# Moving PSUM evacuations, masks and one wait in the recurrence stage of a fused two-block kernel

## The chip, the cores and the metric

The kernel runs on one core of a Trainium2 chip. It is one program with an instruction stream of its own for each engine: TensorE (PE in the profile, with its weight loads as PEld), VectorE (DVE), ScalarE (ACT), GpSimd (POOL) and SyncE (SP), which issues nearly all transfers. The engines meet only through semaphores. The metric is the time on the device in microseconds (us), the median of three runs.

## The reference, cut to what matters

Two transformer blocks run one after the other on 256 tokens of width 2048, all in float32. The first has an RWKV-7 recurrence beside a pooling mixer, then a feed-forward part with a short convolution; the second has a convolution, a windowed attention and another feed-forward part. The change lies in the first half of the first block:

```python
mod = silu(c) @ w_ada + b_ada                       # six vectors of 2048: "ada"
h = rmsnorm(x, norm1_g) * (1 + sc1) + sh1
p = h @ w_in                                        # r, k, v, three small inputs, pool part
p = p + mu * (token_shift(p) - p)                   # for the RWKV columns
w = -softplus(-(w0 + tanh(xw) @ w2)) - 0.5          # "lora" decay
a = sigmoid(a0 + xa @ a2);  g = sigmoid(xg) @ g2
...
# scan over the tokens, a 64x64 state S for each of 16 heads
S = S * w_t + (S @ a_t) b_t^T + v_t k_t^T
y = S @ r_t
...
z = pool_w[g] @ (mean over the last 2, 4, 8, 16 tokens - u) + pool_b   # pooling mixer
mix = concat([y_rwkv, z * pool_scale]) @ w_out
x = x + gt1 * mix
x = x + gt2 * conv_ffn(rmsnorm(x, norm2_g) * (1 + sc2) + sh2)
```

## The kernel before, in words

Everything is kept transposed: features on the 128 partitions, the 256 tokens along the free axis. The weights come as 519 chunks of 1 MB through a ring of four buffers, `raw`. So that float32 weights go through TensorE exactly enough, each half chunk (128x1024) is split in two: ScalarE writes the high part `whi` (`cut_hi`, line 1278), VectorE the rest, `wlo = raw - whi` (`cut_lo`, line 1734), and TensorE multiplies eight pairs of matmuls for it (lines 630 and 631), each pair with the activations' own high and low parts `act`. A ring buffer is loaded again (line 535) once both `cut_lo` of its chunk are done. The chunks of `w_ada` are used by TensorE straight from `raw` (line 679, `ada_chunk`) and free their buffer when TensorE has used them. SyncE issues all these transfers in one fixed order, so a transfer also waits for all that stand ahead of it.

No planner orders the work: each engine's stream is written out by hand as a loop over steps `n`, and in a step the calls stand in the order in which the engine runs them. An engine that waits for a semaphore holds up all that stands behind it.

The stretch that the change touches has five parts, `segment(s)` for s = 0 to 4:

- Part 0, the opening (`opening()` on TensorE), has steps 2 to 11. Each step multiplies one half chunk of the projection (`full_half`), and between them stand ada chunks and small products: `lora_decay(j)` (line 764, j = 0 and 1 in step 3, then 2 in step 4 and 3 in step 5), `lora_gate` (lines 774 and 775), and `pool_step(j)` (line 1073, two each in steps 10 and 11). `lora_decay(2)` writes the banks of `lora_decay(0)` again and so waits until ScalarE has read these (`lora_out`, four activations of line 1375). ScalarE reads the pool products in `pool_outputs` (line 1467, two activations for each j, signal `pool_out`).
- Parts 1 to 3 have 16 steps and run the recurrence for one group of heads (products, an inversion of small triangular matrices in five levels, then four chunks of 64 tokens) between the quarters of the next projections. A `quarter` is four pairs of matmuls. Step 0 begins with a quarter and then `products_step` (line 795), whose results VectorE multiplies by masks (`masked_products`, line 1940); `turn_step` (lines 811 and 813) transposes the operands and writes into the same banks as the products, so it waits for the masks. In the steps 7 to 11 a chain goes from chunk to chunk: `r_step` (lines 892 and 898) takes the old state, `u_step` (line 915) solves for the updates, `s_step` (lines 926 and 939) makes the new state. The part of the output that comes from the old state lies in the bank into which the next `s_step` writes; ScalarE copies it out (`state_part`, line 1422, into the tensor `t2`, shown as `t` or `t_71`), and `s_step` waits for that. `y_step` (line 939) waits for the last updates, which VectorE copies out in `u_out` (line 1969, `us`).
- Part 4, the last one, does the same for the last group, while the quarters already belong to the output projection, whose first 8 activation tiles are the pool part of `mix`: ScalarE and VectorE split these in `mixed_high` and `mixed_low` (line 2110), four tiles at a time; the first quarter waits for the first four, the second for all eight. A pair of quarters is added to `x` by VectorE (line 2121), which waits for the second of them.

## Time and profile before

| | |
|---|---|
| Time of the kernel, three runs | 2683.87 us (2682.71 to 2685.06) |
| The profiled execution, first to last instruction (no other time of it is given) | 2692.6 us |
| PE busy | 2619.7 us, 97% |
| DVE busy | 1835.1 us, 68% |
| ACT busy | 1277.2 us, 47% |
| POOL busy | 147.2 us, 5% |
| Mean granted clock of PE | 0.991 |
| Share of the DMA engines' time on the weight queue | 55.9% |

The opening runs from about 155 to 230 us, the parts 1 to 3 from there to about 469 us, the last part to about 540 us. An engine's row in a timeline has its start, how long it took (of a merged row, from the first start to the last end), the line, what it wrote from what, the count, and in brackets how long the engine was idle before it and who released it. PE's clock has two levels here, 2.4 GHz (shown as 1.00) and 1.2 GHz (0.50); a mean between them is a stretch that had both.

### The profile page before, as it was taken

How to read it: one execution, taken by the hardware profiler on the slowest of the kernel's cores; microseconds unless marked ns; L12 is line 12 of the kernel's file. 1: busy time of each engine (PE TensorE's matmuls, PEld its weight loads, DVE VectorE, ACT ScalarE, POOL GpSimd, SP SyncE). 2: the span in 40 equal slices, each digit the busy share in tenths (PEclk: the TensorE clock that was granted, in tenths of full speed). 3: DMA queues.
4: the chain of work that ended last, by engine and by line, in shares of the span. 5: the costliest groups of instructions: out<-in, count | busy, mean ns of one | idle time of the engine just before them, and what ended most of it. 6: DMA issues, size and time to landing. Idle time of an engine off the chain costs nothing.

```text
span 2692.6 us, 48237 instructions
## 1 busy us (share of the span) xinstructions
PE 2619.7 (97%) x17788; PEld 2180.2 (81%) x17788; DVE 1835.1 (68%) x2686; ACT 1277.2 (47%) x1800; POOL 147.2 (5%) x148
## 2 busy tenths in 40 slices
PE   5999999999999999999999999999999999999998
PEld 1566666788888888888888888888888888888887
DVE  1465665778777777655567777777688888886554
ACT  2253334355555555444433356555555555554443
POOL 1311100120000000010000000000100000000000
PEclk8999999999999999999999999999999999999999
DMA  9977777345555555555545544455555555555553
GB/s 370 390 294 278 287 308 296 113 151 190 184 184 184 185 186 187 203 196 210 211 172 188 179 164 157 156 175 197 185 186 192 188 187 187 188 189 208 206 194 138
DMA packets 86806, 554.86 MB, mean 206 GB/s; under 512 B 8496, under 2 KB 8624, under 8 KB 24496
## 3 DMA queue, kind: packets, MB, share of 16 engines
q1 hardware_dynamic: 86272, 551.78, 55.9%
q8 instruction: 74, 1.21, 0.2%
q10 hardware_dynamic: 432, 1.64, 0.2%
q14 instruction: 28, 0.23, 0.0%
HBM read 551.29 MB, written 2.10 MB: 206 GB/s over the span
## 4 chain that ended last, share of the span: by engine, by line
PE 86%; DVE 4%; issue 4%; DMA 4%; ACT 1%; DVEq 0%; POOL 0%; SPq 0%; ACTq 0%; POOLq 0%
PE bank L630 38%; PE bank L631 19%; PE banks L630 15%; PE banks L631 8%; DMA raw<-in_stream_dram 4%; PE bank L679 2%; DVE wlo L1734 2%; DVE yb L2408 0%; DVE yb L2411 0%; PE banks L846 0%; PE banks L1211 0%; PE banks L1231 0%; ACT whi L1278 0%; PE banks L865 0%; PE banks L1220 0%
## 5 line engine op out<-in xcount | busy, mean ns | idle before, releaser
L1734 DVE TENSOR_TENSOR wlo<-raw,whi 128x1024 fp32r<-128x1024 f32 x846 | 1028.2, 1225 | 216.1 <-ACT whi L1278 211.6
L1278 ACT ACTIVATE whi<-raw 128x1024 fp32r<-128x1024 f32 x846 | 877.5, 1051 | 460.7 <-PE bank L631 327.9
L630 PE MATMUL bank<-act,whi 128*128 128x512 f32 x2928 | 1052.6, 402 | 4.4 <-ACT mix L1467 3.0
L631 PE MATMUL bank<-act,wlo 128*128 128x256 f32 x2928 | 821.1, 280 | 0.0
L630 PEld LDWEIGHTS bank<-act,whi 128*128 128x128 f32 x2928 | 549.8, 188 | 158.2 <-issue 20.1
L630 PE MATMUL banks<-act,whi 128*128 128x512 f32 x1792 | 636.6, 398 | 7.9 <-DVE act L1784 6.8
L631 PEld LDWEIGHTS bank<-act,wlo 128*128 128x128 f32 x2928 | 553.6, 189 | 0.7 <-issue 0.5
L631 PE MATMUL banks<-act,wlo 128*128 128x256 f32 x1792 | 504.6, 282 | 0.0
L630 PE MATMUL bank<-ff,whi 128*128 128x512 f32 x1408 | 493.3, 393 | 1.2 <-DVE wlo L1734 1.2
L630 PEld LDWEIGHTS banks<-act,whi 128*128 128x128 f32 x1792 | 338.7, 189 | 94.3 <-issue 12.7
L631 PE MATMUL bank<-ff,wlo 128*128 128x256 f32 x1408 | 392.9, 279 | 0.0
L631 PEld LDWEIGHTS banks<-act,wlo 128*128 128x128 f32 x1792 | 341.3, 190 | 0.0
L630 PEld LDWEIGHTS bank<-ff,whi 128*128 128x128 f32 x1408 | 263.8, 187 | 64.9 <-DVE wlo L1734 1.9
L1562 ACT ACTIVATE yb<-joined,par 128x256 f32<-128x256 f32 x176 | 105.7, 602 | 352.8 <-DVE joined L1754 181.5
L631 PEld LDWEIGHTS bank<-ff,wlo 128*128 128x128 f32 x1408 | 263.8, 187 | 0.0
L2168 DVE SCALAR_TENSOR_TENSOR yb<-joined,par,yb 128x255 f32<-128x255 f32 x352 | 169.3, 481 | 24.5 <-DVE yb L2168 0.9
L2458 POOL TENSOR_TENSOR ssq<-ssq,ft 128x256 f32<-128x256 f32 x75 | 71.4, 952 | 1368.0 <-ACT ft L1548 1349.0
L679 PE MATMUL bank<-raw,crep 128*32 128x512 f32 x768 | 106.7, 658 | 29.0 <-DMA raw<-in_stream_dram 29.0
L630 PE MATMUL bank<-gated,whi 128*128 128x512 f32 x256 | 89.7, 393 | 0.4 <-DVE yb L2408 0.4
L679 PEld LDWEIGHTS bank<-raw,crep 128*32 128x32 f32 x768 | 19.1, 113 | 79.7 <-DMA raw<-in_stream_dram 45.1
L1548 ACT ACTIVATE ft<-x 128x256 f32 (+1 forms) x64 | 26.5, 414 | 105.8 <-DVE x L2120 86.2
L2120 DVE TENSOR_TENSOR x<-bank,x 128x256 f32 (+1 forms) x64 | 27.2, 424 | 70.0 <-PE bank L631 68.9
(277 smaller groups left out, 1898.2 us busy)
## 6 DMA issues: line engine op xcount, KB each, us to landing
raw<-in_stream_dram SPq DMA_DIRECT2D x519, 1024.0 KB, 4.8
x<-in_x_dram SPq DMA_DIRECT2D x1, 2048.0 KB, 13.8
lora_w<-in_lora_dram SPq DMA_DIRECT2D x1, 1536.0 KB, 14.3
pool_w<-in_pool_w_dram SPq DMA_DIRECT2D x1, 1024.0 KB, 12.1
out_dram<-x SPq DMA_DIRECT2D x2, 512.0 KB, 2.8
out_dram<-x ACTq DMA_DIRECT2D x2, 512.0 KB, 3.0
catt<-in_att_dram ACTq DMA_DIRECT2D x1, 576.0 KB, 3.4
par<-in_params_dram SPq DMA_DIRECT2D x1, 541.5 KB, 3.7
```

The costliest lines, as they stand in the source:

```text
L630: nc.tensor.matmul(tile_bank(t), wh, flat(pair[:, kt]), start=starts and n == 0, stop=False)
L631: mm = nc.tensor.matmul(small_half(t), wl, pair[:, kt, 0], start=False, stop=stops and last)
L679: mm = nc.tensor.matmul(ada[32 * g:32 * g + 32, :], crep[:, kt], src[:, 512 * g:512 * g + 512], start=kt == 0, stop=kt == KT - 1, tile_pos ...
L1278: nc.scalar.activation(whi[:, k % RING], raw[:, r % RING, 8 * (k % 2):8 * (k % 2) + 8], ACT.Copy)\
L1548: nc.scalar.activation(ft[:, j % 2], one(x, j + 4 * i), ACT.Square).then_inc(sq_ready, 1)
L1562: nc.scalar.activation(yb[:, j], joined[:, j % 2], ACT.Identity, scale=pcol(conv, 3 * j + tap + 12 * i), bias=pcol(bias, j + 4 * i)).then_ ...
L1734: nc.vector.tensor_tensor(wlo[:, k % RING], raw[:, r % RING, 8 * (k % 2):8 * (k % 2) + 8], whi[:, k % RING].bitcast(F32), ALU.subtract).th ...
L2120: return nc.vector.tensor_tensor(dst, half, dst, ALU.add)
L2168: ins = nc.vector.scalar_tensor_tensor(out=yb[:, j, dst], in0=joined[:, j % 2, src], scalar=pcol(conv, 3 * j + tap + 12 * i), in1=yb[:, j, ...
L2458: nc.gpsimd.tensor_tensor(ssq[:], ssq[:], ft[:, q], ALU.add).then_inc(ssq_ready, 1)
```

## The change

Six edits, and each only moves calls or a wait; no operation is added or taken away.

- On TensorE the wait for all eight pool activations moves from the end of the opening into `products_step` of the first group, behind one quarter.
- On ScalarE, in the opening, `lora_decay(j)` stands ahead of `high_parts` and the shifted tile of its step, and the first two of four `pool_outputs` ahead of those of step 11.
- On ScalarE, in all later parts, `state_part` stands ahead of the shifted tile and of `key_norm`.
- On VectorE, in step 11 of the parts 1 to 3, the second of two `cut_lo` goes behind `u_out`.
- On VectorE, in the last part, the masks go between the two `mixed_low`.
- On TensorE, in the last part, `turn_step` goes from behind the second quarter to behind the first.

```diff
@@ products_step(g), TensorE @@
                 hold(prep_done, g + 1)
+                if g == 0:
+                    pe.wait_ge(pool_out, 2 * NPOOL)
...
@@ recurrence_step(n, g), TensorE @@
-                    if (n, part) == (1, 0):
+                    if (n, part) == ((0, 1) if g == NGROUP - 1 else (1, 0)):
                         turn_step(g)
...
@@ behind the opening, TensorE @@
-            pe.wait_ge(pool_out, 2 * NPOOL)
             for s in range(1, SEGMENTS):
                 segment(s)
...
@@ segment(s), ScalarE @@
+                    if s == 0:
+                        for j in LORA_AT.get(n, ()):
+                            lora_decay(j)
+                        if n == 11:
+                            pool_outputs(0)
+                            pool_outputs(1)
                     if n < 16:
                         high_parts(s, n)
                     if s and n == 1:
                         turned_out(g)
                     if s and 2 <= n <= 6:
                         level_new(g, n - 1)
+                    if s and n in (8, 9, 11):
+                        state_part(g, {8: 1, 9: 2, 11: 3}[n])
                     m = tile_at(s, n)
                     if m is not None:
                         shifted_tile(s, m)
...
-                    if s == 0:
-                        for j in LORA_AT.get(n, ()):
-                            lora_decay(j)
...
                     if s == 0 and n == 11:
-                        for j in range(NPOOL):
-                            pool_outputs(j)
-                    if s and n in (8, 9, 11):
-                        state_part(g, {8: 1, 9: 2, 11: 3}[n])
+                        pool_outputs(2)
+                        pool_outputs(3)
...
@@ recurrence(n, g), VectorE @@
-                if n == 0:
+                if n == 0 and g < NGROUP - 1:
                     masked_products(g)
...
@@ segment(s), VectorE @@
                     if last and n == 0:
                         mixed_low(NR, 4, 0)
+                        masked_products(s - 1)
                         mixed_low(NR + 4, 4, 4)
...
-                        for more in (2, 3) if paired and h % 2 == 0 else () if paired else (2,):
+                        for more in () if paired and h % 2 else (2,) if not paired or n == 11 else (2, 3):
...
                     if s:
                         recurrence(n, s - 1)
+                    if 0 < s < SEGMENTS - 1 and n == 11:
+                        cut_lo(2 * FIRST_CHUNK["wkv"] + wkv_half(s, h) + 3)
```

On ScalarE, at the end of the opening (steps 9 to 11): `mix<-banks` are the eight pool activations, `vraw` two shifted tiles, `whi` the cuts, `ada_row` a copy behind the opening. Before:

```order
L1278 ACTIVATE whi<-raw 128x1024 x2
L1392 ACTIVATE vraw<-joined,om_mu 128x256
L1278 ACTIVATE whi<-raw 128x1024 x2
L1392 ACTIVATE vraw<-joined,om_mu 128x256
L1467 ACTIVATE mix<-banks,pbs,par 128x256 x8
L1344 ACTIVATE ada_row<-bank 128x512
```

And now:

```order
L1279 ACTIVATE whi<-raw 128x1024 x2
L1393 ACTIVATE vraw<-joined,om_mu 128x256
L1279 ACTIVATE whi<-raw 128x1024
L1468 ACTIVATE mix<-banks,pbs,par 128x256 x4
L1279 ACTIVATE whi<-raw 128x1024
L1393 ACTIVATE vraw<-joined,om_mu 128x256
L1468 ACTIVATE mix<-banks,pbs,par 128x256 x4
L1345 ACTIVATE ada_row<-bank 128x512
```

Four of the eight now stand ahead of the last cut of the opening and of the tile behind it; the other four stay where they were.

On ScalarE, in the steps 8 and 9 of part 1 (the parts 2 and 3 read the same): `t_71<-banks` are the copies of `state_part`, `rraw` the shifted tiles, and the table load with `small` is `key_norm`. Before:

```order
L1278 ACTIVATE whi<-raw 128x1024 x2
L1392 ACTIVATE rraw<-joined,om_mu 128x256
L1453 ACT_TABLE_LOAD
L1453 ACTIVATE small<-bank 128x8
L1422 ACTIVATE t_71<-banks 128x2x64 x2
L1392 ACTIVATE rraw<-joined,om_mu 128x256
```

And now:

```order
L1279 ACTIVATE whi<-raw 128x1024 x2
L1423 ACTIVATE t_71<-banks 128x2x64
L1393 ACTIVATE rraw<-joined,om_mu 128x256
L1454 ACT_TABLE_LOAD
L1454 ACTIVATE small<-bank 128x8
L1423 ACTIVATE t_71<-banks 128x2x64
L1393 ACTIVATE rraw<-joined,om_mu 128x256
```

The first of the two copies has passed the tile, the table load and the small activation.

On VectorE, at the start of the last part: `act<-mix` are the two `mixed_low`, `nb` the masks, `x<-bank` the sum of the first output tile, `tinv` the start of the inversion. Before:

```order
L2110 TENSOR_TENSOR act<-mix,act 128x4x256 x2
L1734 TENSOR_TENSOR wlo<-raw,whi 128x1024
L1940 TENSOR_TENSOR nb<-banks,cw 128x512 x4
L1734 TENSOR_TENSOR wlo<-raw,whi 128x1024
L2121 SCALAR_TENSOR_TENSOR x<-bank,mod,x 128x256 x2
L1952 TENSOR_TENSOR tinv<-bm,cw 128x256
```

And now:

```order
L2117 TENSOR_TENSOR act<-mix,act 128x4x256
L1944 TENSOR_TENSOR nb<-banks,cw 128x512 x4
L2117 TENSOR_TENSOR act<-mix,act 128x4x256
L1738 TENSOR_TENSOR wlo<-raw,whi 128x1024 x2
L2128 SCALAR_TENSOR_TENSOR x<-bank,mod,x 128x256 x2
L1956 TENSOR_TENSOR tinv<-bm,cw 128x256
```

The masks have passed one `mixed_low` and one cut; what stands ahead of the sum `x<-bank` is the same work in another order.

## Rows read from the trace of the kernel before

**Rows 1.** Waits of PE, 150 to 600 us (engine, line, released by: total, times, longest).

```profile
PE banks L926 <- ACT t L1422: 4.7, 3, 1.6
PE banks L764 <- ACT aa L1375: 3.6, 1, 3.6
PE bank L630 <- ACT mix L1467: 3.0, 1, 3.0
PE banks L939 <- DVE us L1969: 2.5, 3, 0.8
```

**Rows 2.** Windows: busy us (count) of PE, PEld, DVE, ACT, POOL, then PEclk, DMA.

```profile
170.00:175.00 5.00, 3.27 (x24) 1.07 (x28) 4.60 (x9) 5.00 (x14) 0.00 (x0) 0.71 1.01 426
...
230.00:235.00 5.00, 4.67 (x68) 3.95 (x72) 1.76 (x2) 1.70 (x3) 0.00 (x0) 0.66 0.55 202
```

**Rows 3.** Timeline of PE in the opening, decays (L764) and ada chunks (L679).

```profile
162.17 1.96 PE L764 MATMUL banks<-lora_x,lora_w 64*64 64x256 f32 x32
...
171.73 1.72 PE L764 MATMUL banks<-lora_x,lora_w 64*64 64x256 f32 x16 [3.58 <-ACT aa L1375]
173.38 2.93 PE L679 MATMUL bank<-raw,crep 128*32 128x512 f32 x16
...
186.63 1.92 PE L679 MATMUL bank<-raw,crep 128*32 128x512 f32 x16
```

**Rows 4.** Timeline of ACT in the opening, the cut of step 3.

```profile
168.78 1.06 ACT L1278 ACTIVATE whi<-raw 128x1024 fp32r<-128x1024 f32 x1 [6.00 <-DMA raw<-in_stream_dram]
```

**Rows 5.** DMA issue at 164.9 us (step 4's later ada chunk): KB, us to landing.

```profile
raw<-in_stream_dram SPq DMA_DIRECT2D x1, 1024.0 KB, 8.8
```

**Rows 6.** DMA issue at 176.9 us (step 6's later ada chunk).

```profile
raw<-in_stream_dram SPq DMA_DIRECT2D x1, 1024.0 KB, 10.4
```

**Rows 7.** Timeline of PE at the start of part 1: quarter, products.

```profile
230.32 0.80 PE L630 MATMUL bank<-act,whi 128*128 128x512 f32 x1 [3.04 <-ACT mix L1467]
...
233.18 2.11 PE L795 MATMUL banks<-ar,bk 64*64 64x128 f32 x64
```

**Rows 8.** Timeline of ACT, the last cut of the opening and the pool activations.

```profile
225.18 1.06 ACT L1278 ACTIVATE whi<-raw 128x1024 fp32r<-128x1024 f32 x1 [12.40 <-DMA raw<-in_stream_dram]
...
226.54 3.73 ACT L1467 ACTIVATE mix<-banks,pbs,par 128x256 f32<-128x256 f32 x8
```

**Rows 9.** Timeline of PE in part 1, steps 8 and 9.

```profile
276.31 0.40 PE L898 MATMUL banks<-ar,state 64*64 64x64 f32 x8
...
282.12 0.27 PE L926 MATMUL banks<-tok 64*64 64x64 f32 x2 [1.58 <-ACT t L1422]
...
284.35 0.34 PE L892 MATMUL banks<-state,ar 64*64 64x64 f32 x8
```

**Rows 10.** Timeline of DVE in part 1, steps 8 to 11.

```profile
279.81 0.43 DVE L1969 COPY us<-banks 64x256 f32<-64x256 f32 x1
...
281.65 0.69 DVE L1908 TENSOR_TENSOR ft<-ft,kraw 128x512 f32<-128x512 f32 x1
...
293.90 2.35 DVE L1734 TENSOR_TENSOR wlo<-raw,whi 128x1024 fp32r<-128x1024 f32 x2
296.27 0.43 DVE L1969 COPY us<-banks 64x256 f32<-64x256 f32 x1
```

**Rows 11.** Timeline of PE at the start of the last part.

```profile
472.50 0.50 PE L630 MATMUL bank<-act,whi 128*128 128x512 f32 x1 [1.32 <-DVE act L2110]
...
477.26 0.41 PE L813 MATMUL banks<-res,bk 128*128 128x128 f32 x2 [1.67 <-DVE nb L1940]
...
482.82 0.69 PE L846 MATMUL banks<-tinvt,bm 64*64 64x64 f32 x32 [0.54 <-DVE tinvt L1956]
```

**Rows 12.** Timeline of DVE at the start of the last part.

```profile
474.64 2.48 DVE L1940 TENSOR_TENSOR nb<-banks,cw 128x512 f32<-128x512 f32 x4
...
478.16 1.00 DVE L2121 SCALAR_TENSOR_TENSOR x<-bank,mod,x 128x256 f32<-128x256 f32 x2
479.42 1.47 DVE L1952 TENSOR_TENSOR tinv<-bm,cw 128x256 f32<-128x256 f32 x1 [0.25 <-POOL bm L2498]
```

## The prediction, made before the changed kernel was run

> **What bounds the kernel now.** TensorE is busy nearly all the time, so I began with the table of what it waited for in the stretch that the change touches, and took each wait to its place in the timelines. The reader should see there that four kinds of wait lead the list [rows 1]: 3.6 us once for the decay activations, 3.0 us once for the pool activations, 4.7 us in three waits for the state copy, 2.5 us in three waits for the update copy. The masks cost 1.7 us once more [rows 11]. That is 15.5 us in all, and each has an edit. Next come the windows: behind the two long waits the clock was lower, 0.71 and 0.66 as means over 5 us [rows 2], so those waits cost more than their length. Last come the landings of the weight transfers in the opening, since a TensorE that arrives earlier may find its chunk missing.
>
> **The change part by part.** *Decays.* The eight decay products go out at 162.17 and take 1.96 us, to 164.13 [rows 3]. ScalarE then had a cut at its head whose chunk landed only at 168.78 [rows 4], and the evacuations stood behind it; so TensorE, ready for the third decay at 171.73 - 3.58 = 168.15, stood still [rows 3]. Now the eight evacuations come first. At 0.47 us each, the price of the pool activations (3.73 / 8) [rows 8], they end at about 167.9, the first four, for which TensorE waits, at 166.0. The wait goes, and the cut behind them loses nothing, since its chunk lands later still. What is late next is a transfer: the later ada chunk of step 4 is issued at 164.9 and lands 8.8 us later, at 173.7 [rows 5]. Half of 1.92 us [rows 3] behind that TensorE is through with it, at 174.7 instead of 173.38 + 2.93 = 176.31: a gain of 1.6 us, or 1.1 if that chunk still runs at the low clock (1.46 us). Two steps on there is another such chunk, issued at 176.9 and landed 10.4 us later, at 187.3 [rows 6], while TensorE wanted it at 186.63 + 0.96 = 187.6 [rows 3]. If it lands when it did, only 0.3 us is left; if it comes 8.8 us after its issue, as the other, it stays at 1.1 to 1.6. I take 0.9, nearer to the second, as nothing in the change moves that issue (it stands behind a cut that depends on the one at 168.78). Below nothing it can't go: the later evacuations put a cut off by at most 4 x 0.47 = 1.9 us, and cuts run three halves ahead of their use.
>
> The Trainium skill, "DMA: Bandwidth & Descriptors", section "Queues, rings and completion order", says that a DMA engine takes turns between the rows that have work for it, so that one engine's share of a chunk can be held up by a transfer of another row, and with it the chunk's semaphore. The trace has a late chunk of that kind (10.4 us against 8.8), though no row here names its cause; by that rule the delay need not come back, and the term would be 1.1 to 1.6 and not 0.9.
>
> *Pool wait.* TensorE was ready at 230.32 - 3.04 = 227.28 and began the products at 233.18 [rows 7]: 5.90 us for one quarter. At the full clock two quarters of the last part ran from 472.50 to 477.26 - 1.67 = 475.59 [rows 11], 1.55 us for one. If nothing else is late, 5.90 - 1.55 = 4.35 us goes, of which 3.04 is the wait and 1.3 the low clock. What is late next is the pool signal itself, now awaited behind that quarter. Even if its last cut starts at 225.18 as before, the last four activations start at 226.54 and end at 226.54 + 4 x 0.47 = 228.4 [rows 8]; TensorE comes at 227.28 - 0.9 + 1.55 = 227.9. So at most 0.5 us of a wait is left, and none if that cut's chunk comes earlier along with TensorE. I take 4.3 (3.8 to 4.35).
>
> *State copy.* In the parts 1 to 3 TensorE waited 1.58 us for the copy [rows 9], which stood behind a tile, a table load and a small activation. Its source was ready at 276.31 + 0.40 [rows 9], over three us before TensorE came, at 282.12 - 1.58 = 280.54. Moved ahead it is done before 280. Next latest is the update copy, done at 279.81 + 0.43 = 280.24 [rows 10], so the wait goes whole. Then VectorE has to make the new state, and it does so behind its preparation, which ends at 281.65 + 0.69 = 282.34 [rows 10]; with some 0.43 for that, an estimate by the update copy, the state is there at about 282.8 and its signal a little later. TensorE, which read it at 284.35 [rows 9], would come at 282.77. So a little comes back, and I take 1.4 a part, 4.2 for three (3 x 0.2 to 3 x 1.58).
>
> *Update copy.* Step 11's copy at 296.27 stood behind two cuts of together 2.35 us [rows 10]; behind one it comes 1.17 us earlier, more than the 0.83 that TensorE waited (2.5 / 3) [rows 1]. The second cut comes 0.43 us later; TensorE uses that half three halves on. I count 2.5 us for the three parts (2.0 to 2.5).
>
> *Masks and turn in the last part.* Here I expect nothing. VectorE's queue up to the first output tile holds the same instructions in another order, so it comes to that tile at 478.16 as before [rows 12]. But the tile needs the second quarter, and this now stands behind the turn. Before, masks (474.64 to 477.12) let the turn start at 477.26; with one `mixed_low` and one cut fewer ahead of them (each a pass over 128x1024, 2.35 us for two [rows 10]) they end at 474.8 and the turn starts at 475.0. Between 477.26 and 482.82 - 0.54 lie the turn, a transposing product and a quarter of 1.55 [rows 11]; of the 3.5 us that this leaves I give the turn 1.9, an estimate. So it ends at 476.9 and the quarter at 478.5. The tile then takes 1.00 us, to 479.5, and the inversion starts there, where it started at 479.42 before, after 0.25 us for GpSimd [rows 12]. TensorE's next level product waits for that chain as it did at 482.82 [rows 11]. The wait of 1.67 thus moves to that product. I take 0 (-0.5 to 2.2, the sum of both waits).
>
> Sum: 0.9 + 4.3 + 4.2 + 2.5 + 0 = 11.9 us off the profiled execution's span of 2692.6 us, which makes 2680.7. No view gives more time around that span. It lies 8.7 us (0.3%) above the median of the timed runs, 2683.87; I take the same 11.9 off the median: 2672.0. Behind the last part TensorE is the engine that the others follow, so what it gains there it keeps.
>
> **The rivals.** *VectorE takes ScalarE's place (0.13).* If the new state or the update copy is what ends last in the parts 1 to 3, a part gains 0.2 in place of 1.4. For it: only 0.3 us lie between 280.24 and 280.54. Against: both rows are of the same execution. 11.9 - 3.6 = 8.3: 2675.6.
>
> *The turn pays too (0.12).* If the second quarter ends sooner than I reckon, or the inversion doesn't wait for the tile, the last part gives up both waits, 1.67 + 0.54 = 2.2 [rows 11], and the first term comes to 1.2: 14.4: 2669.5. Against it is the order on VectorE.
>
> *The gain is lost again (0.06).* What the stage gains is given back where it ends, because the weights of the next phase or a norm set the pace there: then the change doesn't do what it says for the whole, 2683.9. For it: TensorE also has shorter waits behind this stage. Against: they hang on TensorE's own results.
>
> *The clock stays low (0.03).* In place of one wait of 3.58 us the decays now leave two shorter ones with an ada chunk between them, for 168.15 + 1.0 to 173.7. If they bring the clock to its lower level (1.2 GHz) and the opening's small gaps hold it there, then each of seven halves up to 227 costs 2 x (2.86 - 1.55) = 2.6 us more (2.86 is the slow quarter, 230.32 to 233.18 [rows 7]) and each of twelve ada chunks 0.5: 24 us, net 12 slower, 2696. It decides from about 12 us on, that is if the clock stays low over four halves and their ada chunks. Against: after 3.58 us of waiting the mean was 0.71 over 5 us [rows 2], and the two ada chunks of step 6 ran at 1.92 again [rows 3].
>
> The Trainium skill, "TensorE: Matmul & The Clock Gate", section "HAM oscillation — how this bites in real kernels", describes this: gaps in which TensorE waits for a transfer lower its clock each time, and the work behind them starts at the low rate. The rows agree for waits of 3.0 and 3.6 us.
>
> **How the numbers follow.** The forecast has 0.66, its own range is 2669 to 2675.5 (opening 4.1 to 6.0, state and updates 5.0 to 7.2, last part -0.5 to 0.5). With the two nearest rivals I give 2667 to 2679, which leaves out the lost gain, the low clock and a little of the tails. A measurement of this kernel can tell 0.2%, 5.4 us, from no change. Forecast and the first two rivals lie beyond that: 0.91, less 0.03 for tails of the forecast, faster 0.88. The lost gain and those tails, same 0.09. Slower 0.03.
>
> **What would show it.** Right: no wait of L764 for L1375 and none of 3 us before part 1; TensorE waits instead some 2 us at the ada chunks of step 4, perhaps 1 at step 6; PEclk at full level at the start of part 1; no waits of L926 for L1422 and of L939 for L1969; in the last part the turn's wait is shorter and the first level product's longer, with that product at the same distance from the products. Wrong would be new waits of L926 or L892 for VectorE of over 1 us, a level product that starts over 1 us sooner or later, PEclk under 0.9 for more than one window of 5 us in the opening, or a stage that ends earlier while the whole doesn't.

## The result, and the profile after the change

The changed kernel took 2680.14 us (median of 18 executions, 2673.78 to 2688.66); the kernel before, measured beside it on the same chip, took 2686.97 us (18 executions, 2681.47 to 2694.43). The ratio is 0.9971, with a 95% interval of 0.9960 to 0.9982: 7.8 us faster (4.8 to 10.7). The forecast was 11.9 us, 2672.0. The sign was right. The forecast gain was half as large again as the measured one, and the time lies 1.1 us above the upper end of the range. Of the 8.1 us between 2672.0 and 2680.14, 3.1 come from the base: the forecast was taken off 2683.87, the median of three runs, where 18 gave 2686.97.

The profiled execution of the changed kernel spans 2686.9 us. The table of what TensorE waited for from 150 to 600 us (engine, line, released by: total, times, longest):

```profile
PE bank L679 <- DMA raw<-in_stream_dram: 5.6, 5, 2.1
PE banks L848 <- DVE tinvt L1960: 2.6, 1, 2.6
...
PE banks L815 <- DVE nb L1944: 0.8, 1, 0.8
...
PE banks L894 <- DVE state L1984: 0.5, 3, 0.2
```

The four kinds of wait of [rows 1] are gone from this list. In their place stand waits for ada chunks (5.6 us), which the same stretch did not have before, one wait of 2.6 us for the inversion in the last part (0.5 before, [rows 11]), and 0.5 us for the new state. The opening, on TensorE and then as windows (busy us of PE, PEld, DVE, ACT, POOL, then PEclk, DMA):

```profile
168.77 1.09 PE L764 MATMUL banks<-lora_x,lora_w 64*64 64x256 f32 x16
171.97 1.19 PE L679 MATMUL bank<-raw,crep 128*32 128x512 f32 x8 [2.10 <-DMA raw<-in_stream_dram]
174.44 1.93 PE L679 MATMUL bank<-raw,crep 128*32 128x512 f32 x8 [1.28 <-DMA raw<-in_stream_dram]
180.78 1.09 PE L764 MATMUL banks<-lora_x,lora_w 64*64 64x256 f32 x16
```

```profile
170.00:175.00 5.00, 1.75 (x12) 0.36 (x16) 3.94 (x7) 3.32 (x7) 0.00 (x0) 0.78 1.00 423
175.00:180.00 5.00, 5.00 (x20) 3.18 (x13) 1.63 (x3) 0.00 (x0) 0.00 (x0) 0.54 0.64 246
230.00:235.00 5.00, 5.00 (x88) 3.13 (x87) 3.49 (x5) 1.47 (x3) 0.00 (x0) 1.00 0.96 346
```

The window of 175 us in the kernel before, which [rows 2] leaves out:

```profile
175.00:180.00 5.00, 5.00 (x44) 3.15 (x36) 1.60 (x2) 0.54 (x2) 0.00 (x0) 0.95 0.68 246
```

The third decay no longer waits for ScalarE, but two waits for transfers of together 3.38 us stand where one of 3.58 us stood [rows 3], and the clock, which was back at 0.95 from 175 us, is at 0.54 there now. At the start of part 1 the low clock of [rows 2] is gone: 1.00 in place of 0.66.

The start of the last part, on TensorE, VectorE and GpSimd (two of the rows show one of two instructions that the next one shows merged):

```profile
470.37 0.41 PE L815 MATMUL banks<-res,bk 128*128 128x128 f32 x2 [0.81 <-DVE nb L1944]
...
478.96 0.69 PE L848 MATMUL banks<-tinvt,bm 64*64 64x64 f32 x32 [2.56 <-DVE tinvt L1960]
...
480.10 0.63 PE L630 MATMUL bank<-act,whi 128*128 128x512 f32 x1
```

```profile
470.14 1.21 DVE L2117 TENSOR_TENSOR act<-mix,act 128x1024 fp32r<-128x1024 f32 x1
471.27 2.30 DVE L1738 TENSOR_TENSOR wlo<-raw,whi 128x1024 fp32r<-128x1024 f32 x1
471.27 4.51 DVE L1738 TENSOR_TENSOR wlo<-raw,whi 128x1024 fp32r<-128x1024 f32 x2
475.71 0.99 DVE L2128 SCALAR_TENSOR_TENSOR x<-bank,mod,x 128x256 f32<-128x256 f32 x2
476.62 0.41 DVE L1956 TENSOR_TENSOR tinv<-bm,cw 128x256 f32<-128x256 f32 x1
```

```profile
470.30 2.18 POOL L2505 TENSOR_TENSOR bm<-nb,cw 128x512 f32<-128x512 f32 x1 [55.58 <-DVE nb L1944]
470.30 4.40 POOL L2505 TENSOR_TENSOR bm<-nb,cw 128x512 f32<-128x512 f32 x2 [55.58 <-DVE nb L1944]
```

The turn's wait fell from 1.67 us [rows 11] to 0.81, as wanted. But the two cuts of VectorE took 4.51 us, where two take 2.35 [rows 10], and GpSimd's two mask products, which run beside them, 4.40. The level product L848 then waited 2.56 us, and the quarter behind it ran at the low clock (0.63 a matmul in place of 0.40).

### The profile page after: what moved, and what is told of

Same layout as the page of the kernel before. It is cut to its first block, busy times and chain, and to the rows that moved or that the text cites. A ratio compares the mean times of both kernels' runs of the same rounds, so it can differ in the third digit from the quotient of the medians.

```text
span 2686.9 us, 48237 instructions
## 1 busy us (share of the span) xinstructions
PE 2620.7 (98%) x17788; PEld 2181.9 (81%) x17788; DVE 1836.2 (68%) x2686; ACT 1278.0 (48%) x1800; POOL 148.3 (6%) x148
## 4 chain that ended last, share of the span: by engine, by line
PE 89%; DVE 4%; DMA 4%; issue 1%; ACT 1%; DVEq 0%; SPq 0%; ACTq 0%
PE bank L630 39%; PE bank L631 19%; PE banks L630 16%; PE banks L631 8%; DMA raw<-in_stream_dram 4%; PE bank L679 2%; DVE wlo L1738 1%; DVE yb L2415 0%; DVE yb L2418 0%; PE banks L848 0%; PE banks L1212 0%; PE banks L867 0%; PE banks L1232 0%; PE banks L861 0%; PE banks L1075 0%
## 5 line engine op out<-in xcount | busy, mean ns | idle before, releaser
L2175 DVE SCALAR_TENSOR_TENSOR yb<-joined,par,yb 128x255 f32<-128x255 f32 x352 | 169.0, 481 | 24.5 <-DVE yb L2175 0.9
L679 PE MATMUL bank<-raw,crep 128*32 128x512 f32 x768 | 108.2, 660 | 35.5 <-DMA raw<-in_stream_dram 35.4
L679 PEld LDWEIGHTS bank<-raw,crep 128*32 128x32 f32 x768 | 18.6, 112 | 86.0 <-DMA raw<-in_stream_dram 52.1
L1552 ACT ACTIVATE ft<-x 128x256 f32 (+1 forms) x64 | 26.5, 414 | 105.9 <-DVE x L2127 86.2
```

Of the source, the lines that this page charges most:

```text
L679: mm = nc.tensor.matmul(ada[32 * g:32 * g + 32, :], crep[:, kt], src[:, 512 * g:512 * g + 512], start=kt == 0, stop=kt == KT - 1, tile_pos ...
L1552: nc.scalar.activation(ft[:, j % 2], one(x, j + 4 * i), ACT.Square).then_inc(sq_ready, 1)
L2175: ins = nc.vector.scalar_tensor_tensor(out=yb[:, j, dst], in0=joined[:, j % 2, src], scalar=pcol(conv, 3 * j + tap + 12 * i), in1=yb[:, j, ...
```

## The experiments

Fifteen more runs were made, three of them of the two kernels once more. Nine had their time taken in 12 executions each, beside the kernel before on the same chip; the other six have one trace each. The medians of one kernel differ by 3 to 7 us between these sets of runs, more than most single edits move; so places are compared in the traces, by the distance of two rows of TensorE's timeline. The table has five such stretches in us:

- O, the opening: first decay product (L764, 162.17 in [rows 3]) to the key sums (L973).
- P: from there to the products of part 1 (233.18 in [rows 7]).
- S: the parts 1 to 3, each from its products to a second use of line 973, summed.
- A: from there to the next products, with the one pair of ada chunks in each part at which TensorE comes to wait, three stretches summed.
- L, the last part: from its products to the third level (second row of L846).

The points in the kernel before between which S, A and L begin and end:

```profile
188.49 1.05 PE L973 MATMUL bank<-res,t 128*128 128x2 f32 x8
...
300.98 0.95 PE L973 MATMUL bank<-res,zmat 128*128 128x2 f32 x8
...
487.75 0.69 PE L846 MATMUL banks<-tinvt,bm 64*64 64x64 f32 x32
```

| kernel | O | P | S | A | L |
|---|---|---|---|---|---|
| before | 26.3 | 44.7 | 203.7 | 32.3 | 18.5 |
| before_again | 27.5 | 44.1 | 208.0* | 32.3 | 18.6 |
| lora_alone | 26.2 | 44.0 | 204.8 | 32.4 | 18.6 |
| pool_alone | 27.7 | 40.1 | 206.7* | 32.3 | 18.5 |
| state_updates_alone | 26.2 | 44.7 | 197.4 | 34.2 | 18.5 |
| masks_alone | 26.5 | 44.7 | 204.0 | 32.3 | 19.3 |
| the change | 27.1 | 40.1 | 197.6 | 36.9 | 20.8 |
| after_again | 26.2 | 40.1 | 197.2 | 37.2 | 20.8 |
| after_third | 26.3 | 40.1 | 197.2 | 34.6 | 19.5 |
| lora_undone | 26.0 | 40.1 | 197.1 | 34.9 | 20.8 |
| masks_undone | 27.0 | 40.1 | 197.1 | 36.0 | 18.5 |
| masks_lora_undone | 27.4 | 40.1 | 197.1 | 36.7 | 18.5 |
| gpsimd_held | 27.4 | 40.2 | 197.2 | 36.0 | 18.7 |
| levels_early | 25.8 | 40.2 | 197.2 | 34.7 | 17.7 |
| levels_again | 26.3 | 40.2 | 197.6 | 34.6 | 17.7 |
| parts_apart | 27.3 | 40.1 | 203.6* | 33.9 | 17.7 |
| ada_apart | 27.1 | 42.2 | 206.4* | 33.8 | 17.7 |

(*: with a stall of TensorE told of at the end. Where P is 44.0 or 44.1 and not 44.7, S or the stall behind it has the difference: the low clock behind the pool wait then fell behind the products.) The expectations name the point between S and A after the key norms; line 973 sums there for the variance of the outputs, 13 steps into the part.

### Theory A: VectorE and GpSimd hold each other up in the last part

**masks_undone**, against the change:

```diff
-                    if (n, part) == ((0, 1) if g == NGROUP - 1 else (1, 0)):
+                    if (n, part) == (1, 0):
                         turn_step(g)
...
-                if n == 0 and g < NGROUP - 1:
+                if n == 0:
                     masked_products(g)
...
-                        masked_products(s - 1)
```

> The changed kernel with masks and turn of the last part back in their old places. Theory A (GpSimd's mask products now run beside VectorE's two cuts, both take longer, TensorE waits in one piece and its clock falls): 2.3 us faster than the changed kernel (2680.1), about 2677.8; in the trace TensorE needs 13.6 us from the products of the last part to the first level product, no quarter behind it runs at the low clock, and the two cuts take 1.2 us each. Rival, as in my prediction (the order is neutral here): the same as the changed kernel, 2680.1, and the loss seen in its trace is that one execution's.

L fell from 20.8 to 18.5, the old value, as theory A has it. Time 2674.95, ratio to the kernel before 0.9956 (0.9936 to 0.9976), an interval that overlaps that of the change. **masks_alone** puts the lines that this takes out into the kernel before.

> The kernel before with the edits of masks and turn in the last part alone. Theory A: from the products of the last part to the third level 20.8 us in place of 18.5, the two cuts of VectorE 4.5 us in place of 2.4, a wait of 2.5 us of the second level product for VectorE. Rival, my prediction's: 18.0 to 19.0 us.

L 19.3, not 20.8: the wait was 2.56 us and the cuts took 4.52 us as foretold, but here, as in after_third, the clock stayed up behind the wait. So the edit costs 0.8 to 0.9 us by itself and some 1.5 more where the clock falls (three of the five traces that have it as the change does).

**gpsimd_held** lets GpSimd begin only behind the two cuts:

```diff
-            levels(0)
-            with pool.Fori(1, NGROUP) as i:
-                levels(i)
+            for g in range(NGROUP - 1):
+                levels(g)
+            pool.wait_ge(lo_ready, 2 * FIRST_CHUNK["wkv"] + wkv_half(SEGMENTS - 1, 0) + 3 + 1)
+            levels(NGROUP - 1)
```

> The changed kernel, but GpSimd begins the mask products of the last group only when both cuts of the last part's start are done. Theory A (GpSimd and VectorE hold each other up when the cut, which has two inputs in SBUF, runs beside the mask product): the two cuts take 2.4 us instead of 4.5, the first output tile starts 2 us earlier after the products, and the first level product 1 to 1.5 us earlier; whole 1 to 3 us faster than the changed kernel, 2677 to 2679. Rival (the cuts are long for another reason, as their input or the clock): cuts stay at 4.5 us, GpSimd ends over 3 us later and the level product with it: 2 to 4 us slower, 2682 to 2684.

VectorE, GpSimd and TensorE there:

```profile
467.93 2.35 DVE L1738 TENSOR_TENSOR wlo<-raw,whi 128x1024 fp32r<-128x1024 f32 x2
470.43 1.00 DVE L2128 SCALAR_TENSOR_TENSOR x<-bank,mod,x 128x256 f32<-128x256 f32 x2
471.66 1.48 DVE L1956 TENSOR_TENSOR tinv<-bm,cw 128x256 f32<-128x256 f32 x1 [0.23 <-POOL bm L2505]
```

```profile
470.36 2.50 POOL L2505 TENSOR_TENSOR bm<-nb,cw 128x512 f32<-128x512 f32 x2 [59.14 <-DVE wlo L1738]
```

```profile
475.08 0.69 PE L848 MATMUL banks<-tinvt,bm 64*64 64x64 f32 x32 [0.55 <-DVE tinvt L1960]
```

The cuts are back at 2.35 us, the first output tile starts 1.9 us sooner behind the products than with the change, and the level product waits 0.55 us. It comes only 0.5 us sooner, less than expected, since GpSimd begins later here; L is 18.7, 2.1 less than in the change's profile, because the clock also stays up. Time 2681.18, ratio 0.9966 (0.9946 to 0.9987): the intervals of these kernels overlap, the trace tells them apart. The rows also show the kind of holding up. The sum `x`, of which one input lies in PSUM, took its usual 1.00 us beside GpSimd. The start of the inversion `tinv`, with both inputs in SBUF, took 1.48 us where it began while a mask product ran, and 0.41 in the change, where none ran. In the change the two engines' instructions end in turn, each about its usual time behind the other's end: the split that began at 470.14 ends at 471.35, the mask product of 470.30 ends 1.13 us behind that, at 472.48 (a mask product takes 1.25 in gpsimd_held), and the cut of 471.27 ends 1.09 us behind that (1.18). The Trainium skill, "SBUF — State Buffer", section "SBUF: two separate sides", has this as a rule: VectorE with two inputs in SBUF and GpSimd share one pair of ports, whichever instruction comes first holds it to its end, and the other stands still. The trace agrees, with the numbers above.

**levels_early** uses this: VectorE makes the small sums of the inversion while it has to wait for GpSimd anyway, and its cuts come later.

```diff
...
                         mixed_low(NR + 4, 4, 4)
+                        level_begin(s - 1)
+                    if last and n == 1:
+                        level_end(s - 1)
```

(`level_begin` is `level_start` without its last sum, `level_end` that sum; the last group's call in its old place goes.)

> The changed kernel, and in the last part VectorE starts the inversion straight behind the second split of the pool tiles: the three small sums before its first cut, the one behind TensorE's first level product before its second cut. If the level product waited for that chain behind two slow cuts (theory A), it now starts 11.8 to 12.6 us after the last part's products, in place of 14.4 in the changed kernel and 13.6 in the kernel before, with a wait under 0.8 us and no quarter at the low clock behind it: 3 to 4 us faster than the changed kernel at that place, about 2676.5 in all. Rival: the small sums themselves run beside GpSimd and the cuts come so late that a quarter waits for its low parts: a wait of over 1 us for VectorE at a quarter, and nothing gained over the changed kernel.

L was 17.7, 3.1 less than in the change's profile and 0.8 less than before; L848 waited 0.83 us and no slow quarter followed. Time 2680.80, ratio 0.9971 (0.9951 to 0.9991), the change's own ratio: the time shows nothing of the 3 to 4 us that were expected. **levels_again** and **after_third** timed this kernel and the change side by side.

> The kernel of run levels_early once more, timed beside the changed kernel. By the traces 3.1 us less than the changed kernel at the last part's start, and nothing different elsewhere but by chance: 3 us below the changed kernel's median on this chip, about 2677 where that has 2680. Rival (what is gained there is lost behind the stage): the same median as the changed kernel within 1.5 us. In the trace 17.7 us for the last part's start.

> The changed kernel once more, timed beside the others: 2680, that is 7 to 8 us under the kernel before on this chip, if its first ratio holds; by the sum of what the traces show in the stage (4.6 for the pool wait, 6.4 for the copies, 3 to 5 given back at the ada chunks, 0.8 to 2.3 lost in the last part, 0 for the decays) 4 to 7 us under it. In the trace 20.8 us (19.3 where the clock stays up) for the last part's start, and 34.5 to 37.2 us for the three stretches with the ada pairs.

2677.63 against 2683.62, with ratios to the kernel before of 0.9969 (0.9953 to 0.9985) and 0.9978 (0.9962 to 0.9994). That is in the expected direction, but the intervals overlap: the 2.7 us between them (means of L, 20.4 and 17.7) are shown by the traces, not by the times.

### Theory B: the decays' move loses

**lora_undone** moves `lora_decay` back behind cut and tile; **lora_alone** moves nothing else.

```diff
-                    if s == 0:
-                        for j in LORA_AT.get(n, ()):
-                            lora_decay(j)
...
+                    if s == 0:
+                        for j in LORA_AT.get(n, ()):
+                            lora_decay(j)
                     if s and n == 6:
                         keys_out(g)
```

> The changed kernel with the decay activations of the opening back behind the cut and the tile of their step. Theory B (the wait that went has come back as two waits for ada chunks, and the clock is low for the half behind them, so the move loses 0.8 us): 0.8 us faster than the changed kernel, 2679.3; in the trace one wait of 3.6 us for ScalarE, and the means of the clock in the windows of 170 to 180 us as before the change (0.7 and 0.95, not 0.78 and 0.54). Rival, my prediction's 0.9 us gain: 2681.0, and the opening's end 0.9 us later than in the changed kernel.

> The kernel before with the decay activations alone moved ahead. Theory B: the wait of 3.6 us for ScalarE goes, two waits of about 2.1 and 1.2 us for ada chunks come, the half behind them runs at the low clock (0.54 in a window of 5 us), and the stretch from the first decay product to the key sums takes 27.0 to 27.4 us, not less than with the old order (26.1 to 27.4). My prediction's rival: 25.4 us.

lora_undone took 2681.12 us, ratio 0.9969 (0.9949 to 0.9989), O 26.0. lora_alone had the two waits and the slow second chunk, and still an O of 26.2, not the 27.0 to 27.4 that theory B wants. **masks_lora_undone** has both undone:

> Only the pool wait, the state copy and the update copy of the change are left. Theories A and B together: 3.1 us faster than the changed kernel, 2677.0, that is 10 us under the kernel before. My prediction's terms: 11.0 us under the kernel before for these three as well, but 0.9 slower than the changed kernel.

O 27.4, time 2682.27, ratio 0.9969 (0.9947 to 0.9992). Theory B falls, and so does my gain: with the old order O was 26.0 to 27.7 in seven traces (mean 26.8), with the moved one 25.8 to 27.4 in nine (26.6; ada_apart, whose opening has another edit, is left out). The difference of 0.2 us is far within that spread. One execution of levels_early shows why little is left even when all goes well:

```profile
171.57 1.06 PE L679 MATMUL bank<-raw,crep 128*32 128x512 f32 x8 [2.04 <-DMA raw<-in_stream_dram]
174.07 1.06 PE L679 MATMUL bank<-raw,crep 128*32 128x512 f32 x8 [1.43 <-DMA raw<-in_stream_dram]
187.40 1.07 PE L679 MATMUL bank<-raw,crep 128*32 128x512 f32 x8 [0.88 <-DMA raw<-in_stream_dram]
```

Here the second chunk ran at the full clock, as in no other trace with the move, and the fourth decay came 1.6 us earlier than before, counted from the first decay product; 1.1 of that was gone by the key sums, as TensorE now waited for the chunk at 187.40.

### Theory C: what the parts gain meets pairs of ada chunks

**state_updates_alone** is the kernel before with `state_part` ahead and the second `cut_lo` behind; **pool_alone** has the moved pool wait and the split `pool_outputs` (both as in the change's diff); **before_again** and **after_again** are the two kernels once more.

> The kernel before once more, for what differs between two executions of one kernel. Theory C (in the parts 1 to 3 TensorE now comes 2.1 us earlier to a pair of ada chunks that land at the transfers' pace, and waits there): here no waits for these chunks over 0.3 us between 290 and 470 us, and the three parts as long as in the first profile within 0.5 us. Rival (such waits come and go by themselves): waits of 0.4 to 1.4 us for ada chunks here as well, and parts that differ by 1 to 2 us. The opening from the first decay product to the key sums takes 26.3 us here if the move of the decays cost something; by chance alone up to 27.4.

> The kernel before with the edits of the state copy and of the update copy alone. Theory C: each of the parts 1 to 3 gains 2.1 us up to its key norms, and gives back 0.3 to 2.1 of it at the pair of ada chunks behind them (waits of up to 1.4 us for transfers there), 3 to 4 us in all of 6.4. Rival (what is given back comes from the earlier start of part 1 by the pool wait, not from these edits): no waits for ada chunks, all 6.4 us kept.

> The kernel before with the pool wait and the split pool activations alone. From the key sums of the opening to the products of part 1 it takes 40.1 us, where the kernel before takes 44.0 to 44.7 (my term: 4.3 less). Theory C with the wider condition (any earlier TensorE meets the pairs of ada chunks): the first part's gain of 4.3 is partly given back at the pairs of part 1 to 3, 0.3 to 2 us. Rival: with state and update copies still waited for, TensorE is not early enough there, and all is kept.

> The changed kernel once more, for what differs between two executions. Theory C: the parts 1 to 3 take 65.6 us each up to their key norms again, and the three stretches behind these together 34.5 to 37 us (kernel before: 32.3). Theory A: 20.8 us again for the last part's start. The opening takes 25.8 to 27.4 us as in the other kernels: it is decided by the clock behind the two waits for ada chunks, and I expect the second of them at the low clock in most executions.

The pair in part 2 in before_again, state_updates_alone and after_again:

```profile
380.23 1.92 PE L679 MATMUL bank<-raw,crep 128*32 128x512 f32 x16
```

```profile
379.61 1.07 PE L679 MATMUL bank<-raw,crep 128*32 128x512 f32 x8
381.39 1.06 PE L679 MATMUL bank<-raw,crep 128*32 128x512 f32 x8 [0.72 <-DMA raw<-in_stream_dram]
```

```profile
375.93 1.06 PE L679 MATMUL bank<-raw,crep 128*32 128x512 f32 x8 [0.22 <-DMA raw<-in_stream_dram]
378.38 1.06 PE L679 MATMUL bank<-raw,crep 128*32 128x512 f32 x8 [1.38 <-DMA raw<-in_stream_dram]
```

A pair takes TensorE 1.92 us, but when it waits for both chunks their uses begin 2.45 us apart, the pace at which a chunk lands; so a TensorE that comes early loses up to 1.5 us at the second, and something at the first. A is 32.3 or 32.4 in all five traces with the old state and update waits, whatever the pool wait; 34.2 in the one trace with these two edits alone, 34.5 to 37.2 in nine with the pool edit as well. So the give-back belongs to the state and update edits. That it grows with the pool edit is not shown: one trace stands against nine that differ by 2.6 us among themselves. pool_alone gave nothing back (its rival holds), though the stall in its part 1 made TensorE late again.

The transfers show how the two meet. The first chunk of the pair in part 2 goes out when VectorE has done a cut: 63.2 us after the part's products in the kernel before and 63.0 with the change. TensorE now wants the pair at 70.1 us in place of 71.7. Issue, and us to landing, before and with the change:

```profile
375.47 0.33 SPq L535 DMA_DIRECT2D raw<-in_stream_dram  x1
raw<-in_stream_dram SPq DMA_DIRECT2D x1, 1024.0 KB, 5.0
```

```profile
370.62 0.33 SPq L535 DMA_DIRECT2D raw<-in_stream_dram  x1
raw<-in_stream_dram SPq DMA_DIRECT2D x1, 1024.0 KB, 7.5
```

That landing took 4.8 to 5.2 us in all 15 pairs of the five traces with the old waits, and 4.7 to 7.5 in the 27 pairs of the nine. Where it took under 6 us, TensorE waited at most 0.5 us for the pair; where it took 7 or more, 1.4 to 1.8. That is the difference between executions: in after_third the waits at the pairs sum to 1.6 us of 2.2 given back, in after_again to 4.1 of 4.8, with the clock at 1.00 in both. In the change's profile they are 2.3 of 4.6, and there the clock fell behind the wait in part 2 (1.58 us for a chunk, mean 0.89 up to the next products). One thing differs between the two groups: in the nine the next transfer goes out 1.0 to 1.2 us behind the first, in the five it was 2.5. That the transfers hold each other up is a reading and not shown, and why a landing is long in one execution and short in another stays open.

**ada_apart** and **parts_apart** (both on levels_early) put a quarter between the two chunks, ada_apart also in the opening:

```diff
-                        if part == 1 and n % 2 == 0 and not last:
-                            for a in (n, n + 1):
-                                ada_chunk(ADA0 + KT * s + a)
+                        if part == 1 - n % 2 and not last:
+                            ada_chunk(ADA0 + KT * s + n)
```

```diff
-OPEN_ADA = {2: 2, 3: 1, 4: 2, 5: 1, 6: 2, 7: 2, 8: 1, 9: 2, 10: 1, 11: 2}
+OPEN_ADA = {2: 2, 3: 1, 4: 1, 5: 2, 6: 2, 7: 2, 8: 1, 9: 2, 10: 1, 11: 2}
```

> The kernel with the inversion started early (run levels_early), and TensorE uses the second chunk of each ada pair later: in the opening the second of step 4 only in step 5, in the parts 1 to 3 the second of a pair only behind the next quarter. The order of the transfers stays. Theory C (a pair takes TensorE 2.1 us, but two chunks land 2.45 us apart, so TensorE waits 1.4 us for the second whenever it is early): with a quarter of 1.5 us between them these waits go; the stretches from a part's key norms to the next products take 11.2 to 11.9 us, where they took 12.0 to 14.9 with the changed kernel, and the opening from the first decay product to the key sums 24.5 to 25.5 us, where it took 25.8 to 27.4: 2 to 4 us faster than levels_early's trace at these places, about 2674 in all. Rival (the buffer comes free as much later, so the next transfers land later): the waits stand elsewhere in the same parts, and the parts together take as long.

> The kernel with the inversion started early (run levels_early), and in the parts 1 to 3 alone TensorE uses the second chunk of each ada pair behind the next quarter; the opening stays as in levels_early. Theory C: no waits for ada chunks over 0.3 us in these parts, the three stretches from the key norms to the next products together 33.5 to 34 us (34.7 to 37.2 with the pairs, 32.3 in the kernel before), and the parts up to their key norms 65.5 to 66 us; 1 to 3 us faster than levels_early. Rival (a buffer that comes free later puts off the transfers behind it, and what is gained comes back as waits further on): the parts up to the key norms take 1 us or more longer, and nothing is gained.

In both the waits of the parts 1 to 3 for ada chunks are gone and A is 33.8 and 33.9, as theory C has it. The 1.5 us above 32.3 that stay are no waits; part of them is the split itself, since two chunks taken singly need 2 x 1.06 us in place of 1.92. And S grew by 6.4 us in parts_apart: 0.7 each in the parts 1 and 3, and 5.0 in part 2 with the stall below. Times 2682.41, ratio 0.9963 (0.9949 to 0.9978), and 2679.71, 0.9969 (0.9951 to 0.9987): by these intervals not to be told from levels_early. In ada_apart's opening the waits only moved, to 183 us; O stayed at 27.1 where 24.5 to 25.5 was expected, and P became 2 us longer:

```profile
183.39 1.07 PE L679 MATMUL bank<-raw,crep 128*32 128x512 f32 x8 [1.30 <-DMA raw<-in_stream_dram]
185.88 1.93 PE L679 MATMUL bank<-raw,crep 128*32 128x512 f32 x8 [1.42 <-DMA raw<-in_stream_dram]
```

## Why the prediction missed, point by point

**Pool wait: right, and a little small.** Forecast 4.3 (3.8 to 4.35), measured 44.7 - 40.1 = 4.6. Of the late activations nothing was left to wait for, but only just: the last cut of the opening started at 226.76, the activations behind it ended at 228.12 + 1.92 = 230.04, and the products began at 230.12 without a wait. The 0.2 us beyond the range is the quarter, for which the forecast took 1.55: it begins before the product ahead of it has ended, and costs 230.12 - (227.78 + 1.02) = 1.32.

```profile
226.76 1.06 ACT L1279 ACTIVATE whi<-raw 128x1024 fp32r<-128x1024 f32 x1 [6.04 <-DMA raw<-in_stream_dram]
...
228.12 1.92 ACT L1468 ACTIVATE mix<-banks,pbs,par 128x256 f32<-128x256 f32 x4
```

```profile
227.78 1.02 PE L970 MATMUL bank<-ft,res 128*128 128x512 f32 x2
228.23 0.79 PE L630 MATMUL bank<-act,whi 128*128 128x512 f32 x1
...
230.12 1.98 PE L797 MATMUL banks<-ar,bk 64*64 64x128 f32 x64
```

**State copy and update copy: right where they stand.** Forecast 4.2 + 2.5 = 6.7, measured 203.7 - 197.3 = 6.4 (mean S of three executions of the change). The come-back at the new state, foretold as 0.2 a part, was 0.5 us in three waits (the row of L894 above). The rival in which VectorE takes ScalarE's place didn't come.

**The step that said the gain is kept: wrong.** I argued from what stands behind the last part: "TensorE is the engine that the others follow, so what it gains there it keeps". That part can be neither shown nor refuted here, as the stretch behind the level products takes 2191 to 2205 us from trace to trace. But already inside the parts 1 to 3 TensorE came early enough to wait for pairs of ada chunks. I had looked for late transfers in the opening alone, and my rival of the lost gain put the loss behind the stage. Missing term: mean A of the change 36.2 - 32.3 = 3.9 us.

**Masks and turn: wrong.** I took 0 (-0.5 to 2.2); measured is a loss of 1.8 us as a mean of three executions (0.9 without, 2.3 with the fall of the clock). The step that failed is "the same instructions in another order, so it comes to that tile at 478.16 as before". The order on VectorE was the same length only as long as GpSimd was idle; the masks, being earlier, let GpSimd start beside the cuts. So VectorE came to the tile 2.2 us later behind the products; 1.4 of that came back, as GpSimd was done when the inversion began (`tinv` 0.41 in place of 1.47 us, and no wait of 0.25 for GpSimd). The mark of it stood in my own rows: `tinv` took 1.47 us in [rows 12] for 128x256, longer than a 128x1024 cut at 1.18 in [rows 10], and I did not ask why.

**Decays: a gain that isn't there.** Forecast 0.9 (0.3 to 1.6), measured 0.2, which is no difference that these traces can tell. The landing of the late chunk was foreseen (174.44 with the run's offset of 0.7, against 173.7). What failed is the time for that chunk: the sum let it take 0.96 us, or 1.46 where the clock is low. Behind the two waits, which still add up to 3.4 us, it took 1.79 to 1.94 in eight traces of nine, and in the change's profile most of the half behind it ran at the low clock too. No wait followed at step 6, where I had seen perhaps 1 us.

Sum by the traces: 4.6 + 6.4 + 0.2 - 3.9 - 1.8 = 5.5 us. The timed ratios give 7.8 (4.8 to 10.7) and, in after_third, 5.9 (1.6 to 10.2): both contain it. They also reach to 10.7, so that the losses are shown by the traces and not by the times.

Of the signs that I had named for being right these came: no waits of L764 for ScalarE, nor of L926 and L939 for the copies, and TensorE waiting at the ada chunks of step 4. Two spoke against me: the clock under 0.9 in two windows of the opening (0.78 and 0.54), and a level product 0.8 us later, where I wanted the same distance from the products and had set the alarm at 1 us, just too wide to see it.

## What to carry to other kernels

Before moving an instruction on one engine, look at what its earlier result starts on another engine, and whether that then runs beside instructions that read two SBUF tensors: an operation that takes three times its usual time in the trace of before is a warning. Time won ahead of a transfer that lands at a fixed pace is lost at the transfer, so follow TensorE to the next chunk it takes straight from the ring, in every part and not just the first. An edit that has such costs is judged by the distance of two rows in several traces; the whole time here scatters by more than the edit moves.

## What the runs showed of the hardware that was not expected

VectorE and GpSimd, both with two inputs in SBUF, got through 2 x 1.18 us of cuts and 2 x 1.25 of mask products in 4.5 us side by side, nearly as long as one behind the other.

TensorE can stand still in the middle of a row of 32 small matmuls, with nothing in the profile that it waits for. It happened in part 1 of before_again (first fence) and of pool_alone (the same 1.75 and 0.71 us behind the same matmuls), in part 2 of parts_apart (second fence) and in the parts 1 and 2 of ada_apart, and in none of the three profiles of the change:

```profile
259.20 0.45 PE L846 MATMUL banks<-tinvt,bm 64*64 64x64 f32 x13
261.41 0.56 PE L846 MATMUL banks<-tinvt,bm 64*64 64x64 f32 x19 [1.76 <-issue]
```

```profile
331.48 0.45 PE L848 MATMUL banks<-tinvt,bm 64*64 64x64 f32 x12
334.64 0.85 PE L848 MATMUL banks<-tinvt,bm 64*64 64x64 f32 x20 [2.71 <-issue]
335.42 0.79 PE L630 MATMUL bank<-act,whi 128*128 128x512 f32 x1
```

With the clock that falls behind it (0.79 us for a matmul of 0.50) it cost 3 to 5 us. One thing in the traces stands close to it. In the queue `q8 instruction` a transfer of 16 KB starts 2.3 to 2.4 us before each of the seven waits ends: at 258.99 in before_again, at 332.34 in parts_apart.

```profile
q8 instruction: 1, 0.02, 27.8%
```

(before_again, 258.9 to 259.1 us: count, MB, share.) In the kernel before a transfer of this queue starts some 22 us after the products of part 1; in before_again, the same program, none starts between 15.4 and 26.7 us after them. So a late load of instructions is the likely cause. That TensorE waited for it, why it came late, and whether the split of the ada pairs calls it up, stays open.
